# The forget gate f, projected for each token slot in its own direction only, in plain fp32 with five raw weight tiles

**Profile.** How to read it: one execution, slowest core, us unless ns; L and a number is a source line. 1 busy time by engine, 2 the same in 40 slices (tenths; PEclk the granted TensorE clock), 3 DMA queues, 4 the chain that set the end, 5 groups by cost and what they waited for, 6 DMA issues and landing times.

```text
span 568.3 us, 11370 instructions; the slowest of 8 cores (565.4 to 568.3 us)
## 1 busy us (share of the span) xinstructions
PE 505.4 (89%) x3758; PEld 426.5 (75%) x3758; DVE 338.5 (60%) x903; ACT 243.8 (43%) x479; POOL 83.8 (15%) x136
## 2 busy tenths in 40 slices
PE   0368899979998998899997989989899999999994
PEld 0246678867887878878876868779899999866663
DVE  2585768878784532707685685688544333656554
ACT  2362743927627459244344232552212122455542
POOL 0010320000000000143132010051004343300003
PEclk9997899999999999999998999999999999999998
DMA  7999111343054437653430320365997778778701
GB/s 213 334 332 311 42 50 35 121 131 102 11 175 117 145 120 193 210 158 109 149 109 3 112 74 4 116 208 175 332 324 214 235 241 248 227 249 271 241 1 47
DMA packets 26808, 92.23 MB, mean 162 GB/s; under 512 B 3328, under 2 KB 4864, under 8 KB 25600
## 3 DMA queue, kind: packets, MB, share of 16 engines
q1 hardware_dynamic: 25024, 87.59, 48.8%
q10 hardware_dynamic: 1728, 3.92, 2.4%
HBM read 90.57 MB, written 0.92 MB: 161 GB/s over the span
## 4 chain that ended last, share of the span: by engine, by line
PE 56%; DVE 21%; issue 6%; ACT 6%; DMA 4%; SPq 3%; POOL 2%; DVEq 1%; ACTq 0%; POOLq 0%
PE bank L832 12%; PE bank L199 9%; PE bank L200 8%; PE bank L201 8%; DVE xc L1590 6%; DMA mod_w<-in_w_mod 3%; PE bank L862 3%; PE bank L798 2%; PE bank L567 2%; PE bank L502 2%; DVE r L1615 2%; SPq L413 1%; DMA w_raw<-in_w 1%; DVE xc L1588 1%; PE bank L625 1%
## 5 line engine op out<-in xcount | busy, mean ns | idle before, releaser
L832 PE MATMUL bank<-h,w_late 128*128 128x162 f32 x512 | 70.9, 300 | 0.0
L832 PEld LDWEIGHTS bank<-h,w_late 128*128 128x128 f32 x512 | 70.7, 189 | 0.0
L199 PE MATMUL bank<-h_lat_hi,w_lo 128*128 128x512 f32 x160 | 65.7, 411 | 2.1 <-ACT rstd_wide L942 1.3
L201 PE MATMUL bank<-h_lat_hi,w_hi 128*128 128x512 f32 x160 | 63.6, 398 | 0.0
L200 PE MATMUL bank<-h_lat_lo,w_hi 128*128 128x512 f32 x160 | 63.6, 397 | 0.0
L1962 DVE TENSOR_TENSOR w_lo<-w_late,w_hi 128x1024 fp32r<-128x1024 f32 x32 | 39.0, 1225 | 27.7 <-ACT w_hi L1278 27.7
L1329 POOL TENSOR_TENSOR w_lo<-w_raw,w_hi 128x1024 fp32r<-128x1024 f32 x8 | 19.1, 2388 | 186.7 <-ACT w_hi L937 186.5
L1278 ACT ACTIVATE w_hi<-w_late 128x1024 fp32r<-128x1024 f32 x32 | 34.0, 1061 | 25.8 <-PE bank L201 25.7
L567 PE MATMUL bank<-h_own,w_raw 128*128 128x160 f32 x256 | 38.0, 302 | 3.2 <-DMA w_raw<-in_w 2.1
L567 PEld LDWEIGHTS bank<-h_own,w_raw 128*128 128x128 f32 x256 | 35.3, 190 | 5.1 <-issue 4.7
L199 PE MATMUL bank<-w_hi,h_lat_lo 128*128 128x256 f32 x128 | 38.1, 297 | 1.0 <-DVE w_lo L1523 1.0
(11 more groups left out here) (234 smaller groups left out, 1107.3 us busy)
## 6 DMA issues: line engine op xcount, KB each, us to landing
w_late<-in_w SPq DMA_DIRECT2D x72, 512.0 KB, 4.9
w_raw<-in_w SPq DMA_DIRECT2D x64, 512.0 KB, 4.7
mod_w<-in_w_mod SPq DMA_DIRECT2D x8, 1024.0 KB, 18.2
x_lat_raw<-in_x_lat SPq DMA_DIRECT2D x2, 2048.0 KB, 20.6
lru_w_sb<-in_lru_w ACTq DMA_DIRECT2D x4, 640.0 KB, 5.2
x_ctx_raw<-in_x_ctx SPq DMA_DIRECT2D x1, 1184.0 KB, 8.8
pos_cols_sb<-in_pos_cols SPq DMA_DIRECT2D x1, 640.0 KB, 11.0
x_own_sb<-in_x_own SPq DMA_DIRECT2D x1, 640.0 KB, 7.9
```

Of the source, the lines that this page charges most:

```text
L199: nc.tensor.matmul(out, w_lo, x_hi, start=start, stop=False)
L201: return nc.tensor.matmul(out, w_hi, x_hi, start=False, stop=stop)
L832: ins = mm(g.bank[bk.bank(("ff1", m))][:, 0:OWN + 2], g.late[:, n % LATE_RING, k * P:(k + 1) * P], g.h2[:, k, :], start=k == 0, stop=k == ...
```

**Starting point.**

| | us |
|---|---|
| device time, median of 2 runs | 572.27 (571.11 and 573.42) |
| device time of the profiled execution | 569.81 |
| span of that execution, slowest core | 568.3 (8 cores: 565.4 to 568.3) |
| TensorE matmuls busy | 505.4 (89%) |
| TensorE weight loads busy | 426.5 (75%) |
| VectorE busy | 338.5 (60%) |
| ScalarE (ACT) busy | 243.8 (43%) |
| GpSimd (POOL) busy | 83.8 (15%) |
| chain that ended last, share | PE 56%, DVE 21%, issue 6%, ACT 6%, DMA 4% |
| HBM read | 90.57 MB |

**Reference program.**

```python
proj = h @ p['w_in'][l]
hq, hf, hi, hgate, lx, lg = jnp.split(proj, SPLITS, axis=-1)
q = jax.nn.silu(hq).reshape(B, T, N_DIR, HG_HEADS, HG_DK)
fz = hf.reshape(B, T, N_DIR, HG_HEADS, HG_DK)
logf = jnp.log(lb + (1.0 - lb) * jax.nn.sigmoid(fz))
o_f, s_f = hgrn2_chunkwise(q[:, :, 0], logf[:, :, 0], v, hg_s0[:, 0])
o_b, s_b = hgrn2_chunkwise(jnp.flip(q[:, :, 1], 1), jnp.flip(logf[:, :, 1], 1), jnp.flip(v, 1), hg_s0[:, 1])
```

**Modification.** f of a slot is made only in the slot's own direction: the host gives each core twelve more weight tiles (w_slot, a tile for each head and slot, in the direction that this core needs). VectorE adds the high and low part of h to one plain fp32 copy for the slots and the context half (join_slots), the slots' columns lying in the place of parts that are no longer read. Slots, own tokens (minor and major) and the context tail are plain fp32 matmuls on raw tiles; the latent tail of 512 columns stays a product of three. pick_gates is gone. The raw ring grows to five tiles once v is done. The matmul groups of modulation part 4 move from f into the second half of v; the small matmuls of the recurrence are put at new points of f.

```diff
-_mid = ada_part(4) + ada_part(5)
+def f_tiles(h):
+    return ([("fs", SLOTS * h + i) for i in range(SLOTS)] + [("fm", h), ("ada", 8 * 5 + 2 * h), ("f", h), ("ada", 8 * 5 + 2 * h + 1)])
+
...
+
+
 STREAM = ([("lx", 0), ("lx", 1), ("lx", 2), ("v", 0), ("v", 1), ("lx", 3)] + ada_part(2)[:6] + [("v", 2)] + ada_part(2)[6:] + [("v", 3)]
-          + ada_part(3) + [("q", j) for j in range(6)] + [("f", 0), ("q", 6), ("q", 7), ("f", 1), ("f", 2)] + _mid[0:2] + [("f", 3)] + _mid[2:4]
-          + [("f", 4)] + _mid[4:6] + [("f", 5)] + _mid[6:8] + [("f", 6)] + _mid[8:10] + [("f", 7)] + _mid[10:16]
+          + ada_part(3) + ada_part(4) + [("q", j) for j in range(8)] + f_tiles(0) + f_tiles(1) + f_tiles(2) + f_tiles(3)
...
+RAW, MORE_RAW, LATE_RING = 3, 2, 12
...
-         ("f", 0): (0, ("v", 0, 9)), ("f", 1): (1, ("v", 1, 9)), ("f", 2): (2, ("v", 1, 9)), ("f", 3): (0, ("f", 0, 1)),
-         ("f", 4): (1, ("f", 0, 4)), ("f", 5): (2, ("f", 1, 1)), ("f", 6): (0, ("f", 1, 4)), ("f", 7): (1, ("f", 2, 1))}
+         ("f", 0): (0, ("v", 0, 9)), ("f", 1): (1, ("v", 1, 9)), ("f", 2): (0, ("f", 0, 2)), ("f", 3): (1, ("f", 1, 2))}
...
-F_UNITS = ((0, "C", 0, HALF_C), (0, "L", 0, HALF_L), (1, "L", 0, HALF_L), (1, "C", 0, CTX), (1, "L", HALF_L, HALF_L))
-LAST_UNIT = len(F_UNITS) - 1
+TAIL_UNIT = 2
+
+SLOT_H = (("lo", NL), ("hi", 2 * NL), ("lo", 2 * NL + 3 * NC))
+LATE_MODS = (0, 1, 3, 5, 7, 8, 10, 12, 14, 15, 16)
+SLOT_H_STEPS = 2 * SLOTS + 1
 LX01 = ((0, 0), (0, 1), (1, 0), (1, 1), (2, 0), (2, 1))
...
-        if IS_SPLIT(tile):
+        if tile[0] == "f":
+            bk.wait_full(sp, ("f", tile[1], 1))
+        if tile[0] == "fs" and tile[1] % SLOTS == SLOTS - 1:
+            bk.wait_full(sp, ("f", tile[1] // SLOTS, 0))
+        elif tile[0] in ("fs", "fm"):
+            h, i = divmod(tile[1], SLOTS) if tile[0] == "fs" else (tile[1], SLOTS - 1)
+            sp.wait_ge(g.f_used, SLOTS * h + i + 1)
...
-        if n >= RAW:
-            wait_consumed(STREAM[n - RAW])
-        sp.dma_start(g.raw[:, n % RAW, :], a["w"][n]).then_inc(g.raw_in[n % RAW], 16)
+        if RING_BEFORE[n] is not None:
+            wait_consumed(STREAM[RING_BEFORE[n]])
+        elif n >= RAW:
+            bk.wait_full(sp, ("v", 1, 9))
+        source = a["w_slot"][tile[1]] if tile[0] == "fs" else a["w"][SHARED.index(tile)]
+        sp.dma_start(g.raw_tile(tile), source).then_inc(g.raw_in[RING_SLOT[n]], 16)
...
-            if 1 <= i <= 8:
-                ada(2 + half, i - 1)
+            if half == 0 and 1 <= i <= 8:
+                ada(2, i - 1)
+            if half:
+                for n in range(LATE_MODS[i], LATE_MODS[i + 1]):
+                    ada(3 + n // KT, n % KT)
+            if (half, i) == (1, 5):
+                turn(3)
...
+    def f_slot(h, s):
+
+        name, tile = ("f", h, 0), ("fs", SLOTS * h + s)
+        g.wait_raw(pe, tile)
+        if s == 0:
+            bk.wait_free(pe, name)
+        if h == 0 and s == 0:
+            pe.wait_ge(g.slots_made, SLOT_H_STEPS)
+        for k in range(KT):
+            ins = mm(g.bank[bk.bank(name)][:, s * OWN:(s + 1) * OWN], g.raw_tile(tile)[:, k * P:(k + 1) * P], g.slot_h(s, k),
+                     start=k == 0, stop=k == KT - 1)
+        if s == SLOTS - 1:
+            bk.filled(ins, name)
+        else:
+            ins.then_inc(g.f_used, 1)
+
+    def f_own(h, minor):
+
+        name, tile = ("f", h, 1), ("fm" if minor else "f", h)
+        g.wait_raw(pe, tile)
+        if minor:
+            bk.wait_free(pe, name)
+        at = 0 if minor else OWN
+        weights = lambda k: g.raw_tile(tile)[:, k * P:(k + 1) * P]
+        for k in range(KT):
+            ins = mm(g.bank[bk.bank(name)][:, at:at + OWN], weights(k), g.h_own[:, k, :], start=k == 0, stop=k == KT - 1)
+        if minor:
+            ins.then_inc(g.f_used, 1)
+            return
+        for k in range(KT):
+            ins = mm(g.bank[bk.bank(name)][:, 2 * OWN:2 * OWN + HALF_C], weights(k), g.tail_context_h(k), start=k == 0, stop=k == KT - 1)
...
+        split_unit(("f", h, TAIL_UNIT), ("f", h), ("L", HALF_L, HALF_L), inside, KT - 1 if h % 2 else KT // 2)
...
-    for h in range(HEADS):
-        for i, (d, *piece) in enumerate(F_UNITS):
-            split_unit(("f", h, i), ("f", 2 * h + d), piece, lambda: inside(h, i), KT - 1 if i == LAST_UNIT and h % 2 else KT // 2)
-            behind(h, i)
-            if i in (1 + h // 2, LAST_UNIT):
-                at = 4 * h + 2 * (i // LAST_UNIT)
-                for n in range(at, at + 2):
-                    ada(4 + n // KT, n % KT)
...
-        to, c0, n = ((g.sg_min, HALF_L, HALF_C), (g.sg_min, 0, HALF_L), (g.f, 0, HALF_L), (g.f, LAT, CTX), (g.f, HALF_L, HALF_L))[i]
-        bk.read(do(to[:, c0:c0 + n], g.bank[bk.bank(name)][:, 0:n], ACT.Sigmoid), name)
+        bank = g.bank[bk.bank(name)]
+        if i == 0:
+            slots = bank[:, 0:SLOTS * OWN].rearrange("p (s n) -> p s n", s=SLOTS)
+            split = lambda x, n: x.rearrange("p (s n) -> p s n", n=n)
+            do(split(g.f[:, 0:SLOTS * NL], NL), slots[:, :, 0:NL], ACT.Sigmoid)
+            ins = do(split(g.f[:, LAT:LAT + SLOTS * NC], NC), slots[:, :, NL:OWN], ACT.Sigmoid)
+        elif i == 1:
+            for to, c0, at, n in ((g.sg_min, SLOTS * NL, 0, NL), (g.sg_min, HALF_L + SLOTS * NC, NL, NC), (g.f, SLOTS * NL, OWN, NL),
+                                  (g.f, LAT + SLOTS * NC, OWN + NL, NC + HALF_C)):
+                ins = do(to[:, c0:c0 + n], bank[:, at:at + n], ACT.Sigmoid)
+        else:
+            ins = do(g.f[:, HALF_L:LAT], bank[:, :], ACT.Sigmoid)
+        bk.read(ins, name)
...
-    def pick_gates(h):
-
-        for u in range(LAST_UNIT):
-            bk.wait_read(dve, ("f", h, u))
-        for s in range(SLOTS):
-            for at_f, at_min, n in ((NL * s, NL * s, NL), (LAT + NC * s, HALF_L + NC * s, NC)):
-                vec.copy_predicated(g.f[:, at_f:at_f + n], g.pick[:, s:s + 1].broadcast_to([P, n]), g.sg_min[:, at_min:at_min + n]
-                                    ).then_inc(g.picked, 1)
+    def join_slots():
+
+        whole = lambda x, c0, n: x[:, :, c0:c0 + n].bitcast(F32)
+        for v_block in range(4):
+            bk.wait_full(dve, ("v", 1, v_block))
+        made = 0
+        for s in reversed(range(SLOTS)):
+            plane, at = SLOT_H[s]
+            out = g.joined[plane]
+            last = s == SLOTS - 1
+            order = lambda x: x[:, :, ::-1] if last else x
+            tt(order(out[:, :, at:at + NL]), order(whole(g.h_hi["L"], s * NL, NL)), order(whole(g.h_lo["L"], s * NL, NL)), ALU.add
+               ).then_inc(g.slots_made, 1)
+            tt(out[:, :, at + NL:at + OWN], whole(g.h_hi["C"], s * NC, NC), whole(g.h_lo["C"], s * NC, NC), ALU.add
+               ).then_inc(g.slots_made, 1)
+            made += 2
+            dve.wait_ge(g.slots_made, made)
+        tt(g.joined["hi"][:, :, 0:HALF_C], whole(g.h_hi["C"], HALF_C, HALF_C), whole(g.h_lo["C"], HALF_C, HALF_C), ALU.add
+           ).then_inc(g.slots_made, 1)
...
     scans(2)
+    join_slots()
+    modulation(3)
```

More of the change, by code:

```diff
@@ L71, with ring @@
 ADA_PARTS = [("first", chunk) for chunk in range(CHUNKS)] + [2, 3, 4, 5]
-MOD_BANKS = [(7, 3)[i % 2] for i in range(CHUNKS)] + [7] * 4
+MOD_BANKS = [(7, 3)[i % 2] for i in range(CHUNKS)] + [7, None, 7, 7]
+THIRD = ADA_PARTS.index(3)
 HALF_K = KT // 2
 COND_COLS = 32
-RAW, LATE_RING = 3, 12
+RAW, MORE_RAW, LATE_RING = 3, 2, 12
+FIRST_WIDE = STREAM.index(("q", 0))
+def ring():
+    slots, turns, before, used = [], [], [], {}
+    for n in range(len(STREAM)):
+        m = n - FIRST_WIDE
+        slot = n % RAW if m < 0 else (m % (RAW + MORE_RAW) if m % (RAW + MORE_RAW) >= RAW else (FIRST_WIDE + m % (RAW + MORE_RAW)) % RAW)
+        before.append(used.get(slot, [None])[-1])
+        used.setdefault(slot, []).append(n)
+        slots.append(slot)
+        turns.append(len(used[slot]))
+    return slots, turns, before
+RING_SLOT, RING_TURN, RING_BEFORE = ring()
 PLACE = {("lx", 0): (0, None), ("lx", 1): (2, None), ("lx", 2): (1, None), ("v", 0): (0, ("lx", 0, 2)),
          ("v", 1): (2, ("lx", 1, 2)), ("lx", 3): (1, ("lx", 2, 2)), ("v", 2): (1, ("lx", 3, 2)), ("v", 3): (2, ("v", 0, 9)),
[2 rows of a table removed]
+         ("f", 0): (0, ("v", 0, 9)), ("f", 1): (1, ("v", 1, 9)), ("f", 2): (0, ("f", 0, 2)), ("f", 3): (1, ("f", 1, 2))}
 V_PAIRS = slice(0, 3, 2), slice(1, 3)
@@ L142, in main_units @@
     units += [("v", 0, i) for i in range(5, 10)] + [("v", 1, i) for i in range(10)]
-    units += [("q", j) for j in range(8)] + [("f", h, i) for h in range(HEADS) for i in range(5)]
+    units += [("q", j) for j in range(8)] + [("f", h, i) for h in range(HEADS) for i in range(3)]
     units += [("gate", j) for j in range(4)] + [("lg", j) for j in range(4)]
@@ L153, in aux_units @@
     level = lambda b, *ls: [("level", b, l) for l in ls]
-    return (gates(0) + gates(1) + gates(2) + gates(3) + keys(0) + adds(0) + [("diag", 0)] + level(0, 0)
```

(184 more changed lines are left out.)

32 lines of the change are left out of this document (9 added, 23 removed).

**After the run.** The edit cost 1.5% of the run time.

The changed kernel takes 580.21 us (median of 11 runs, 577.18 to 586.88) against 570.86 us for the kernel before on the same chip (10 runs): 1.0152 times as long, 95% interval 1.0129 to 1.0175. The forecast was 556 us. In some executions of any kernel the cores of one die, sometimes of both, show a lower granted clock and the time is some per cent longer (586.88 us is one of them); ratios and conclusions go by the others.

A forecast was written before the change was run, and what follows sets the result against it. The prediction took TensorE to bound the kernel where the change acts: 14 us saved in f plus 3 us of waits, less 1 to 2 us of new waits, gives 16 us and 556 us, range 546 to 565 us.

The forecast's parts named there:

- One head of f falls from 22.4 to about 19 us on TensorE: TensorE in f: narrower plain fp32 units for slots, own tokens and context tail save 3.4 us per head.
- half as many columns: TensorE in f: most of the gain from halving columns is eaten by slower plain fp32 and narrow units.
- New waits take back 1 to 2 us: Deduction from the summed gains: new waits would cost only 1 to 2 us.
- the whole sum of 16 us: Total predicted gain: 14 us from f plus 3 us of shorter waits, less 1 to 2 us of new waits.
- The strongest way to the other side: In-order TensorE waits for VectorE, ACT and POOL steps as much as it saves; near 570 us; within 2% given 0.25.
- VectorE's keys start 10 us earlier: VectorE's first key work, at 257.13 us before, starts about 10 us earlier, since only the slot unit gates it.
- Moving the modulation groups to v is neutral: Eight modulation matmul groups leave f for the second half of v; TensorE is full in both, so no net effect.
- the two raw tiles give 3 us: Two more raw tiles remove 2.1 us of own units' weight waits and some ACT waits: about 3 us.
- join_slots (VectorE's adding of the two parts of h) falls where VectorE waits anyway: Some 6 us more on VectorE before the last recurrence scan, where it waits; lost predicated copies are of the same size.
- the forecast 14 us in f: TensorE saving over the four heads of f, at 3.4 us less per head.

**Why the prediction was wrong.**

The main cause: on POOL the split of the next head's f weights (their low part, made from the raw tile) stands ahead of the finished head's keys, and that raw tile, loaded through a ring of five in the new tile order, arrives late. TensorE waited 19.4 us for keys where the kernel before waited 4.1 us, and with POOL's order turned and nothing else the kernel took 563.5 us instead of 580.2 us, faster than the 570.9 us of before.

- *One head of f falls from 22.4 to about 19 us on TensorE.* Right: 18.4 us, the 160-column units at 2.17 us each. That the gain is small was right too, though "half as many columns" was too much (1,440 are left of 1,920 in a head): a 160-column plain fp32 matmul takes 0.27 us, a 512-column one of fp32r 0.23 us, three for a product. The Trainium skill, "FP8 and Floating Point Precision", section "TensorE Precision Notes", says that true fp32 makes four passes through the array; by that 4 x 160 columns at 2.4 GHz would be 0.267 us (an estimate from that page), and the trace agrees with its 0.271 us.
- *New waits take back 1 to 2 us.* This is the step that failed. In f, waits on POOL's keys and on k_mixed (keys that ACT copies for the next small matmuls) rose from 6.7 us to 26.6 us, by more than the whole sum of 16 us. The prediction priced durations on TensorE and free DMA time, and did not follow the new tile order through the ring to the engine that is next to use the tile: ACT waited 5.1 to 5.6 us for it in heads 1 to 3, and POOL behind ACT. The transfers themselves were not slower: from issue to landing a raw tile took 4.3 to 4.5 us in the median over the whole kernel, 4.7 us before. POOL worked its queue in order: it idled 15.45 us in front of the split while the decays of head 0 had been ready for 5.0 us. The Trainium skill, "PSUM — Partial Sum Buffer", section "Engine vs sequencer instructions", says that the queues of ScalarE, VectorE and GpSimdE are strict FIFO; the trace agrees, with those 15.45 us.
- *The strongest way to the other side: TensorE waits in its queue for key, level and state steps, and the time stays near 570 us.* The place was right, the reason was not. Those steps did not merely keep their pace; they were held up by something new, and with f also beginning later the time went past 570 us. With POOL's order turned, part of that rival appears as it was put: 3.9 us of wait on VectorE's state steps (2.1 us before), and 7.0 us when the tile also comes early.
- *VectorE's keys start 10 us earlier.* Right when counted from the start of f, and of no use: VectorE's first work on f came 8.8 us after the start of f instead of 20.1 us, which is at 252.6 us instead of 257.1 us as f itself began later. But the last decay scan of head 0 still ended at 266.4 us (266.1 us before), since it needs ACT's part of the tail.
- *Moving the modulation groups to v is neutral; the two raw tiles give 3 us; join_slots (VectorE's adding of the two parts of h) falls where VectorE waits anyway.* The 3 us came on average: from the first q unit to f it took 19.4 us over the cores instead of 22.8 us. On the slowest core it was 21.4 us instead of 21.9 us, and own units still waited 2.9 us for raw tiles there, 2.1 us before. The move was not neutral: q began 5.8 us later (219.3 instead of 213.5 us), and so f 2.5 us later on average and 6.8 us on the slowest core. The groups, 4.3 us, and TensorE's waits for modulation tiles ahead of q, 1.0 to 2.2 us on each core where there were none before, add up to about that. Yet with the groups back in f it began no earlier (239.0 against 238.7 us), as the last gate matmuls of the RG-LRU then waited 3.4 to 4.8 us for VectorE's modulation step, which stands behind join_slots. In the changed kernel TensorE shows no such wait, and VectorE idles for 6.15 us behind join_slots and the modulation step. How early f could begin with neither the groups nor join_slots ahead of it is open.

With the main cause taken away, 563.5 us are left, 7.5 us above the forecast. Some of it is the later start of f (239.2 us on average, 236.3 us before). From there to the first out unit it is 147.2 us, where 158.1 us less the forecast 14 us in f and the 4.3 us of moved groups (0.54 us each) would be 140; of those 7 us, some 5.6 are what the waits on k_mixed (6.4 us, 2.6 before) and on VectorE's states (3.9 us, 2.1 before) grew by, an estimate from the slowest core of each kernel.

**What to carry to other kernels.**

When the order of a weight stream changes, follow each tile to its first user: which buffer it takes, whose use frees it, and what stands behind that user in its queue. In an in-order queue, put work that is ready and that another engine waits for ahead of work that waits for a transfer, even if the engine is only 13% busy. A saving on the bounding engine counts only as far as the engines that feed it at fixed points come along.

**What the runs showed of the hardware.**

After its wait of 9.22 us for the keys of head 0 the work of TensorE was slower too: the nine transposes of those keys took 2.15 us, and 1.17 us in the kernel with POOL's order turned, where there was no wait. The stretches of the changed kernel by engine (us, busy time and instructions of PE, PEld, DVE, ACT and POOL, granted clock, DMA share, GB/s) show a clock of 0.74 around that wait, that is, part of the time at the lower of its two levels, 1.2 instead of 2.4 GHz:

```profile
250.00:270.00 20.00, 17.91 (x124) 15.38 (x122) 8.61 (x25) 9.35 (x21) 2.35 (x1) 1.00 0.64 206
270.00:290.00 20.00, 12.87 (x90) 12.29 (x91) 4.84 (x19) 3.63 (x9) 5.43 (x9) 0.74 0.24 75
```

With POOL's order turned the same stretch, 270 to 290 us, has a clock of 1.00. In the kernel before, the same nine transposes for head 1 took 2.15 us too, behind a wait of 2.66 us, and the clock of 290 to 310 us is 0.91 there:

```profile
303.10 2.15 PE L590 MATMUL bank<-ident_sb,k 128*128 128x128 f32 x9 [2.66 <-POOL k L1341]
```

So these waits of TensorE cost more than their length: on the slot unit behind the transposes after the 9.22 us wait, 3.03 us in the chain, it is another 0.9 us over the 2.17 us of such a unit. From the start of f to the first out unit, on the slowest core of each kernel, TensorE waited 28.5 us instead of 10.5 us and had some 20 us less to do (4.0 us in each of four heads, 4.3 us of moved groups); the stretch became 2.9 us longer, some 5 us more than these terms give. That the lower clock is what these 5 us are is likely, but not shown.
